# Matmuls of zeros into unused PSUM banks at points of a two-layer hybrid trunk where TensorE waits

## What was changed

A helper `keep(bk, n)` issues n matmuls of bf16 zeros (128 rows, 128 columns of weights, 512 columns streamed) into bank bk, whose content nobody reads afterwards. It is called after three of the norm sums and ahead of one, before the low-rank products of each layer (40 in layer 0, 8 in layer 1), after each of their blocks of `a`, `g` and value residual (2 each), after the router's ranking and after the first gathering of tokens. Nothing else is altered, and no engine waits for these matmuls except TensorE itself, in order.

```diff
--- before.py
+++ after.py
@@ -1588,6 +1588,11 @@
             def mm(dst, lhs, rhs, start=True, stop=True, **kw):
                 return pe.matmul(dst, lhs, rhs, start=start, stop=stop, **kw)
 
+            def keep(bk, n):
+
+                for _ in range(n):
+                    pe.matmul(bank(bk), zeros16[:, 0:P], zeros16[:, 0:512], start=True, stop=True, skip_group_check=True)
+
             def take_za(key):
 
                 n = za[0]
@@ -1685,6 +1690,7 @@
             def mixer(l):
                 if l > 0:
                     mean_square(2 * l)
+                    keep(5, 14)
                 f0 = MIX_FILLS * l
                 z_blocks(l, "pc", 0, [(0, 4), (1, 2)])
                 z_blocks(l, "z", 0, [(2, 4), (3, 4)])
@@ -1696,6 +1702,7 @@
                     give_za((l, "z", NB_RKV + 1), [(wv[:, k, :], hT[:, k, :]) for k in range(KC)], rows=VR)
 
                 pe.wait_ge(small_in, SMALL[l])
+                keep(4, (40, 8)[l])
                 pe.wait_ge(lora_ready, 2 * (l + 1))
                 for t in range(NT):
                     tk = slice(P * t, P * t + P)
@@ -1705,13 +1712,16 @@
                 for b in range(4):
                     c = slice(P * b, P * b + P)
                     give_za((l, "a", b), [(lora_w[32:64, c], lora_in[32:64, :])])
+                    keep(4, 2)
                 for b in range(4):
                     c = slice(P * b, P * b + P)
                     give_za((l, "g", b), [(lora_w[64:P, c], lora_in[64:P, :])])
+                    keep(4, 2)
                 for b in range(4 * l):
                     c = slice(P * b, P * b + P)
                     pe.wait_ge(mix_done, ZMIX[l] + NB_RKV + 2)
                     give_za((l, "vres", b), [(w0_sb[VR, c], vres_in[VR, :])])
+                    keep(4, 2)
                 pe.wait_ge(kksq_ready, l + 1)
                 for b in range(4):
                     give_zd([(bones, e1[:, b, :])])
@@ -2091,7 +2101,9 @@
             mixer(0)
 
 
+            keep(5, 20)
             mean_square(1)
+            keep(5, 24)
             pe.wait_ge(zd_free, ZD[0, "end"])
 
             def clear(b):
@@ -2118,6 +2130,7 @@
 
 
             mean_square(3)
+            keep(5, 26)
             pe.wait_ge(h_ready, KC * 3)
             pe.wait_ge(zd_free, ZD[1, "end"])
             for t in range(NT):
@@ -2139,6 +2152,7 @@
             mm(ps_t[:, 512 + 2 * NE:512 + 3 * NE], ones, half1, False, True).then_inc(rank_ps, 1)
 
 
+            keep(2, 26)
             pe.wait_ge(tok_lo_ready, NT)
 
             def spread(dst, lhs):
@@ -2176,6 +2190,7 @@
                 last.then_inc(comb_ps, 1)
 
             gather(0)
+            keep(4, 26)
             pe.wait_ge(jobs_ready, 1)
             last_pair = pe.value_load(job_i[0:1, N_JOBS + 3:N_JOBS + 4], min_val=NE // 2 - 1, max_val=N_JOBS // 2 - 1)
             with pe.Fori(0, last_pair) as pair:
```

## The program it belongs to

```python
for l in range(DEPTH):                      # DEPTH = 2
    h, gate = _ada(x, c, ada_w[l, 0], ada_b[l, 0], norm_g[l, 0])   # RMS norm, scaled and shifted by c
    z = h @ w_cat                           # one projection for three mixers and three gates
    y_pool = _pool_mixer(z[..., :OFF_CONV], ...)
    y_conv = _conv_module(z[..., OFF_CONV:OFF_RWKV], ...)
    y_rwkv, v_l = _rwkv7_branch(z[..., OFF_RWKV:OFF_GATE], ..., vres)
    merged = g_p * y_pool + g_c * y_conv + g_r * y_rwkv
    x = x + gate * (merged @ w_o[l])
    h, gate = _ada(x, c, ada_w[l, 1], ada_b[l, 1], norm_g[l, 1])
    y = _swiglu(h, ...) if l % 2 == 0 else _moe(h, ...)            # _moe: top 2 of 8 experts
    x = x + gate * y
return _rms(x, final_norm_g)

def _rwkv7_branch(...):                     # the preparation of the recurrence
    w = -jax.nn.softplus(-(w0 + jnp.tanh(wd) @ w2)) - 0.5
    a = jax.nn.sigmoid(a0 + ad @ a2)
    g = jax.nn.sigmoid(gd) @ g2
    if vres is not None: v = v + (v_first - v) * jax.nn.sigmoid(v0 + vd @ v2)
    kk = k * k_scale, divided by its norm over each head
    ...
```

## Where the time went without the edit

| what | value |
|---|---|
| median of 3 runs | 2038.41 us (2037.23 to 2041.44) |
| profiled execution, its own time | 2044.73 us |
| its span in the profile | 2042.9 us |
| TensorE matmul (PE) busy | 1871.6 us, 92% |
| VectorE (DVE) busy | 1458.5 us, 71% |
| ScalarE (ACT) busy | 956.2 us, 47% |
| mean granted TensorE clock | 0.945 of full |
| chain that ended last | PE 78%, DVE 12%, DMA 4%, issue 3%, ACT 2% |

### Profiler output for the unedited kernel

The page is one execution under the profiler, slowest core; times in us unless marked ns, Lnnn a source line. Parts: engine busy times, 40 slices in busy tenths (PEclk is TensorE's granted clock), DMA queues, the critical chain, the costliest instruction groups (busy, mean ns, idle before and its releaser), DMA issues.

```text
span 2042.9 us, 29280 instructions
## 1 busy us (share of the span) xinstructions
PE 1871.6 (92%) x11534; PEld 1558.4 (76%) x11534; DVE 1458.5 (71%) x1417; ACT 956.2 (47%) x812; POOL 103.7 (5%) x151
## 2 busy tenths in 40 slices
PE   2978989879998989899599999999999999999995
PEld 2857878758887868788488888888888888888884
DVE  5376654665542855533689998999989999889994
ACT  0112121044432131210377776777767777677772
POOL 0130110200002002100000000000000000000000
PEclk7888988889998979989699999999999999999997
DMA  9461341785523514512499998999989999899990
GB/s 347 152 237 43 116 176 47 270 276 185 185 89 116 173 66 169 185 43 82 150 346 367 358 375 315 355 362 371 370 301 363 368 371 370 304 357 371 371 357 21
DMA packets 220521, 504.57 MB, mean 247 GB/s; under 512 B 9808, under 2 KB 36560, under 8 KB 220320
## 3 DMA queue, kind: packets, MB, share of 16 engines
q1 hardware_dynamic: 207680, 458.56, 61.6%
q0 software_dynamic: 12768, 44.96, 6.4%
HBM read 502.43 MB, written 1.05 MB: 246 GB/s over the span
## 4 chain that ended last, share of the span: by engine, by line
PE 78%; DVE 12%; DMA 4%; issue 3%; ACT 2%; DVEq 0%; POOL 0%; SPq 0%; ACTq 0%; POOLq 0%
PE ps L1589 23%; PE ps L1968 17%; PE ps L1970 17%; PE ps L1969 17%; DMA wide<-in_ada_w 4%; DVE wide L988 2%; DVE conv_y L1122 2%; DVE w_lo L1325 2%; PE ps L1984 1%; PE ps L2147 1%; DVE scr L963 1%; DVE rkv L1059 1%; ACT w_hi L813 1%; DVE tmp L1058 1%; DMA cst<-in_consts 0%
## 5 line engine op out<-in xcount | busy, mean ns | idle before, releaser
L1325 DVE TENSOR_TENSOR w_lo<-ring,w_hi 128x2048 fp32r<-128x2048 f32 x369 | 840.2, 2291 | 144.9 <-ACT w_hi L813 144.8
L813 ACT ACTIVATE w_hi<-ring 128x2048 fp32r<-128x2048 f32 x369 | 707.7, 1919 | 323.0 <-PE ps L1970 319.1
L1968 PE MATMUL ps<-w_hi,f_hi 128*128 128x512 f32 x1072 | 426.5, 398 | 9.2 <-DVE f_lo L1426 7.5
L1970 PE MATMUL ps<-w_hi,f_lo 128*128 128x512 f32 x1072 | 419.6, 391 | 0.0
L1969 PE MATMUL ps<-w_lo,f_hi 128*128 128x512 f32 x1072 | 419.2, 391 | 0.0
L1589 PE MATMUL ps<-h,ring 128*128 128x256 f32 x1392 | 322.5, 391 | 10.6 <-ACT h L677 5.6
L1589 PEld LDWEIGHTS ps<-h,ring 128*128 128x128 f32 x1392 | 267.7, 194 | 53.7 <-issue 8.7
L1968 PEld LDWEIGHTS ps<-w_hi,f_hi 128*128 128x128 f32 x1072 | 202.3, 189 | 51.5 <-issue 9.3
L1970 PEld LDWEIGHTS ps<-w_hi,f_lo 128*128 128x128 f32 x1072 | 202.2, 189 | 44.0
L1969 PEld LDWEIGHTS ps<-w_lo,f_hi 128*128 128x128 f32 x1072 | 202.6, 189 | 40.5
L1968 PE MATMUL ps<-w_hi,act_hi 128*128 128x512 f32 x536 | 213.7, 399 | 8.8 <-DVE act_lo L1341 8.0
(11 more groups left out here) (278 smaller groups left out, 1581.4 us busy)
## 6 DMA issues: line engine op xcount, KB each, us to landing
ring<-in_moe_w SPq DMA_DIRECT2D x336, 1024.0 KB, 7.1
wide<-in_ada_w POOLq DMA_DIRECT2D x84, 512.0 KB, 4.9
ring<-in_w_in SPq DMA_DIRECT2D x20, 2048.0 KB, 8.9
ring<-in_ffn_w SPq DMA_DIRECT2D x66, 512.0 KB, 4.5
ring<-in_w_o SPq DMA_DIRECT2D x4, 2048.0 KB, 11.3
ring<-in_ada_w SPq DMA_DIRECT2D x3, 2048.0 KB, 21.2
ring<-in_rwkv_proj SPq DMA_DIRECT2D x2, 2048.0 KB, 7.8
ring<-in_w_in SPq DMA_DIRECT2D x2, 1024.0 KB, 7.9
```

The source lines that it names most:

```text
L813: act.activation(w_hi[:, slot % N_SPLIT, :], pieces[:, slot, :], ACT.Identity).then_inc(hi_ready, 1)
L1325: dve.tensor_tensor(w_lo[:, slot % N_SPLIT, :], pieces[:, slot, :], w_hi[:, slot % N_SPLIT, :].bitcast(f32), ALU.subtract).then_inc(split_ ...
L1968: pe.matmul(dst, lh, rh, start=first, stop=False, skip_group_check=True)
L1970: return pe.matmul(dst, ll, rh, start=False, stop=last, skip_group_check=True)
```

## Expected

Outside two long matmul stages the prediction saw a chain across engines, with short TensorE pieces at half clock. Halving pieces gave 22.8 us at best, less 4 for overruns and open gaps: 2020 us, range 2008 to 2034.

## Measured

The edit hardly moved the run time (+0.44%).

The changed kernel takes 2049.53 us (median of 12 runs, 2040.09 to 2056.43) against 2038.99 us for the kernel before on the same chips; the ratio is 1.0044, with a 95% interval of 1.0031 to 1.0056. By the ratio it is slower by some 9 us; the two medians lie 10.5 us apart. A trace shows one execution, and the two that are set side by side here were each longer than the median of their kernel (2044.73 us before, 2052.31 us after), so a difference of a few microseconds between single stretches need not come from the change. TensorE is busy for longer and at a higher mean clock: 1921.3 us against 1871.6, and 0.955 of full against 0.945.

The account below looks back on a forecast made before the run.

Parts of the forecast that it names:

- a block and its fillers take what the block alone takes now: Blocks of `a`, `g` and value residual: with two fillers each at full clock, the 9.63 us piece stays as long.
- The counter-case: Zeros don't raise the clock, overrun their gaps and add 17 us behind low-rank blocks: about 2070 us; slower given 0.09.
- The first low-rank products of layer 0: Low-rank stretch of layer 0, on the chain: 7.17 us at half clock would lose 3.5 us.
- The products just behind them: Products right after layer 0's first low-rank products, on the chain: would lose about 1.5 us.
- The norm sums before the FFN: Norm ahead of the FFN, on the chain: 6.74 us would lose 3.3 us.
- Router and transposes: Router, on the chain: 7.00 us would lose 3.5 us, and the transposes behind it 1.5 us.
- The starts of FFN and experts: Both stages start at half clock after waits; 24 and 26 fillers fit, saving 2 us at each, 4 together.
- The start of layer 1: Opening of layer 1: should give 2 us.
- the first gathering: First gathering of tokens: should give 2 us.
- Layer 1's decay products: Decay products in layer 1: should give 1.5 us.

## Review

### Why the prediction was wrong

**Outcome and main cause.** Forecast were 2020 us and a chance of 0.84 for faster; measured 2049.5 us, ratio 1.0044 (1.0031 to 1.0056), outside the range of 2008 to 2034. The 40 zeros that stand in pairs behind the blocks of `a`, `g` and value residual make the change slower. Nearly all of them run at half clock, 0.48 us each, on the chain, between blocks where TensorE had not waited. Without them and with all the others the kernel took 2031.5 us, ratio 0.9974 (0.9960 to 0.9988), so by the ratios they cost 14 us. Their durations on the chain agree: 7 pairs of 0.97 us in layer 0, and in layer 1 a way from the first low-rank product to the value residual of 25.7 us in place of 15.4, 17 us together. Alone they cost more than that, ratio 1.0131 (1.0107 to 1.0156), with part of it in stalls described below. Taking them out of the changed kernel also moved the instructions behind them; over the two stretches from an inverse root to the next reciprocal of VectorE, where nothing else differs, this made 1.6 us in the changed kernel's favour, so it does not carry the 14 us.

**The step that failed: "a block and its fillers take what the block alone takes now".** This assumed that two zeros of 128 rows beside each block of few rows raise the clock. The trace of the changed kernel from 718 to 738 us has 20.00 us of work in 20.00 us at a granted clock of 0.50, the clock that the kernel before had in its low-rank products without zeros (0.50 from 140 to 145 us). In layer 1 the clock fell while pairs and blocks alternated, from pairs of 0.54 us to pairs of 0.96 us. The price followed: 0.97 us for each pair beside 1.15 us of block. The prediction had said itself that products of 1 to 32 rows do not keep the clock up, and then counted on a mix of which they are more than half. With the 40 zeros ahead of layer 0's low-rank products cut to 32 rows, and the pairs left out, these 40 matmuls took 13.87 us in a row against 8.80 us with 128 rows, and the clock fell from 1.00 to 0.50 while TensorE was never idle. The Trainium skill, "TensorE: Matmul & The Clock Gate", section Part 1, says that the clock is set by how busy the array has been lately, and gives 426.7 and 215.7 ns between starts of 512 columns at the two levels; the traces agree with the two figures (0.43 and 0.22 us) and with a clock that falls in idle time, but a queue that was busy throughout was held at the lower level here, and the measurement decides.

**The counter-case was seen, and weighed too low.** The prediction priced the 40 at 17 us if the clock stayed low, and said that gains and losses would then cancel; it gave a slower kernel a chance of 0.09. The price was about right: in layer 0 the inverse root came 7.2 us late with that layer's pairs alone, and in layer 1 the way from the norm to the root was 12.0 us longer with its pairs alone. The gains that were to cancel it were the other error.

**The gains: forecast 18.8 us, measured about 5 (ratio 0.9974 without the pairs).** Term by term, in the kernel without the pairs where nothing else is said:
- The first low-rank products of layer 0, forecast to lose 3.5 of 7.17 us: right where the clock held. They took 3.71 us, and 7.17 us again when the 40 zeros ahead of them (and 8 in layer 1) were taken away too. That kernel had no gain left (ratio 1.0006, 0.9998 to 1.0015), but for further reasons as well: layer 1's first products took 6.10 us in place of 3.65, and a stall of 3.44 us, told below, fell into layer 1. In the changed kernel itself the first products of layer 0 took 6.43 us: a wait of 1.22 us behind the zeros, and the clock fell shortly after.
- The products just behind them, forecast to lose 1.5: nothing. From the first block of `a` to the end of the products for the norm of `kk` it took 11.5 us both before and without the pairs, at a clock of 0.50 in both.
- The norm sums before the FFN, forecast to lose 3.3 of 6.74 us: they took 3.72 us, and no gain from it shows: the stretch between VectorE's reciprocals that ends at this norm took 79.1 to 81.7 us in the kernels with these zeros and 78.9 to 82.6 us in those without. In the changed kernel the sums were done at 421.8 us, but VectorE was at an ada step that its transfer had held up until 421.24 us, and took up the norm at 422.47 us. The wait that ended last was another.
- Router and transposes, forecast to lose 5.0 of 10.3 us: in the changed kernel 5.75 and 3.52 us against 7.00 and 3.25, so 1.0 us in all, and 4.67 and 3.52 us without the pairs, 2.1 us. The clock fell again during the router's matmuls of 8 columns.
- The starts of FFN and experts, 4.0 us: in the changed kernel 24 and 26 zeros ended 2.9 and 2.8 us before the data came, and the first matmuls still ran at 0.43 us from start to start for some three microseconds. Without the pairs the waits were 2.4 and 2.2 us; the FFN's first matmuls still ran so, the experts' at 0.23 us.
- The start of layer 1, 2 us, and the first gathering, 2 us: about right. In the changed kernel the stretch from 641 to 645 us ran at 1.00 where it had been 0.50, and the gathering took 4.0 us where it had taken 5.5. Without the pairs the way from the norm that opens layer 1 to its inverse root took 96.9 us, against 98.6 to 99.9 us in the four kernels without zeros there. Layer 1's decay products, 1.5 us: 0.5, as the clock there was at 1.00 for most of them before as well (4.13 us against 3.65).

**What was in no term: where the added instructions push the rest.** 24 short zeros at the start of the kernel, in a wait of 25 us, lengthen nothing there, and with them alone the kernel took 2051.8 us, ratio 1.0059 (1.0041 to 1.0076). 128 of them cost nothing: 2039.9 us, 1.0000 (0.9990 to 1.0011). The queue that brings instructions moved 0.92 MB in 56 packets, 16 KB each, and 57 with the 128 zeros. 128 matmuls with their weight loads are 256 instructions, one packet if an instruction has 64 bytes, an estimate that this pair of runs bears out. That TensorE stands for such packets is seen in their times: in all 48 stalls of 0.6 us and more in the recurrences of the ten traces it went on 1.2 to 1.8 us after a packet had landed. The 24 stalls of over 2 us, up to 3.9 us, lay under loads of 285 to 411 GB/s; where next to nothing was loaded, they took 0.7 to 1.6 us. From the inverse root to the next reciprocal of VectorE, where nothing was edited, 24 added matmuls made layer 0 3.5 us and layer 1 4.5 us longer, 8 of the 12 us. The Trainium skill, "Runtime: NRT & Kernel Launch", section Instruction fetch mechanics, says that an engine's instruction memory is refilled in blocks of 16 KiB, 256 instructions, by a DMA queue of its own, and calls the crossing of a block mostly hidden. The traces agree on the block; in the recurrences of this kernel, where a matmul of 64 rows with its weight load takes some 31 ns (128 in 3.95 us), the crossing is not always hidden. For the changed kernel this is a minor part: from the inverse root to the next reciprocal layer 0 is 1.1 us shorter than before and layer 1 2.1 us longer. But in the kernel with the pairs alone, which cost 27 to 29 us where their own durations give 17 to 19, these stretches are 3.0 and 4.3 us longer; and with the zeros of norms, router and experts alone layer 1's is 5.4 us longer, which goes far to explain that this kernel showed no gain.

**What stays open.** How a weight load lengthens the stalls is not shown: the packet itself was on its way for 0.9 to 1.5 us with and without a load, so the rest is lost before it starts. The terms above that gained add up to more than the 5 us measured, and the rest was not followed. From the router's ranking to the last norm the kernels with zeros there took 1029.6 to 1032.4 us and those without 1031.4 to 1033.9 us, so a gain of a microsecond or two is likely and not shown.

### What to carry to other kernels

Here zeros kept TensorE's clock up where they filled a wait by themselves, and not between products of few rows. So put them into a wait, right up to the work behind it, and do not put them between pieces that are on the chain before a trace has shown the clock there: here they were paid at the clock that they failed to raise. Before counting a faster piece as a gain, look at what the engine behind it is doing at that moment; here the halved norm sums ended in front of a transfer and gave nothing. Before calling a lead at some point of a trace a gain, look at a kernel that cannot have it: the one with 128 harmless zeros was 5.6 us ahead at the norm that opens layer 1 and no faster in the end. And where TensorE runs thousands of short unrolled instructions, compare a change of the instruction count with one padded to a whole packet of 16 KB, since 24 harmless matmuls moved this kernel by 0.6%.

### What the runs showed of the hardware

- 24 added matmuls in free time cost 11.5 us, 128 cost none (2051.75 and 2039.87 us against 2040.22): the cost goes by where the rest then lies within the 16 KB packets of TensorE's program, and not by the number added.
- TensorE went on 1.2 to 1.8 us after an instruction packet had landed in all 48 stalls of 0.6 us and more that waited for nothing else; they took 0.7 to 1.6 us beside an idle DMA and up to 3.9 us beside a load of 285 to 411 GB/s.
- The granted clock was 0.50 for 20 us in which TensorE was busy throughout, nearly half of it with full-height zeros; and it fell to 0.50 under 40 gapless matmuls of 32 rows (13.87 us, one execution) that at 128 rows kept it at 1.00 (8.80 us).
- Behind the same 40 zeros the clock fell once during the low-rank products that follow (6.43 us, after 1.22 us of wait) and once not (3.71 us, after 0.99 us of wait). One execution each; that the wait made the difference is not shown.
